# The first attention step of a hybrid decoder kernel: where its rows, keys and bias are loaded, and where its gate chain runs

## The chip, the cores and the metric

The kernel runs on one core of one Trainium2 chip. The metric is the device time of one execution in microseconds (us), and lower is better. The engines are named as in the profile: PE (TensorE, with its weight loads as PEld), DVE (VectorE), ACT (ScalarE), POOL (GpSimd) and SP (SyncE, which here only issues transfers). Each engine works through its own list of instructions in order, and waits on semaphores that other engines or transfers raise.

## The reference

One inference step of one decoder layer, for a prompt of 1024 tokens (with 16 meta tokens ahead of it) and for 8 running sequences with one new token each. In short:

```
h = layer_norm(concat(meta_tokens, x_prompt))          # 1040 rows of 1024; the kernel pads to 9 blocks of 128
q_g, k_g, v_g, r_g, lr_g, q_a, k_a, v_a, gate_a, gate_b = split(h @ w_in)
log_a = log_sigmoid(lr_g @ gk_up + gk_bias) / 16       # per head and channel
o_g = gated linear attention(q_g, k_g, v_g, log_a)     # 4 heads, a running state of 128 x 256 each
o_a = sliding-window attention(q_a, k_a, v_a)          # window 128, 16 heads on 4 key heads, relative bias, sinks
y_g = rms_norm(o_g) * gla_norm_g * silu(r_g)
merged = sigmoid(gate_a) * y_g + sigmoid(gate_b) * o_a
h1 = layer_norm(ALPHA * h + merged @ w_out)
out = layer_norm(ALPHA * h1 + hierarchical_moe(h1))    # 32 experts, top 2
```

The outputs are the rows of the prompt and of the 8 sequences, the states of the linear attention and the key and value windows.

## The kernel before

Every product is made of float32 values that are split into a high and a low part, so one product is three matmuls (x_hi by w_hi, x_hi by w_lo, x_lo by w_hi). The program is a row of stages, with a hand-written order on each engine.

**The projection stage** computes the "narrow" columns: for each of four groups g (a linear-attention head with its four query heads and one key head) five chunks c of 128 columns (q_g, k_g, two of q_a, and k_a with v_a), and the gate's log values as a sixth. A unit is one chunk for one third `tc` of the rows (3 blocks, 384 columns): 24 matmuls (lines 1987 to 1989) into one of three banks of PSUM. `evacuate` on ACT (line 1068) copies the bank to one of three `ev` tiles and stores it to `nd_dram[g, block]` by a transfer from ACT's queue (line 1070, semaphores `n_sto0` to `n_sto2`). `n_acc` counts units that PE has finished, `n_ev` those that ACT has copied out. A unit may start when the unit three before it has been copied. The last six units are group 3's chunks 3 and 4, three thirds each. The weights of a chunk pass through five pairs of `wn` tiles; for all but the first five chunks only `wn0`, `wn1` and `wn2` are used, in turn. Meanwhile SP also loads group 0's wide columns (v, r and the two gates) into the two halves of `braw`, ACT copies them to `w_hi`, and DVE makes `w_lo` (line 1423, semaphore `b_lo`).

**The attention steps** follow: 4 groups of 9 blocks, one step for each. In a step PE does, in this order: the v and r columns of the block (24 matmuls of 512 columns, lines 1947 to 1949); the scores of the block's queries with its keys (line 2045; 8 matmuls in the first step, 16 in others) and a transpose of the values (line 2050); two products on decayed keys `kk` and queries `qq` (lines 2056 and 2057); the two gate columns (24 matmuls of 512 columns, or 48 of 256 in a group's first step); the transposes of the softmaxed scores (line 2072); and the rest (lines 2079 to 2090). The block's narrow rows are the tile `nd[s]` (128 x 768, semaphore `b_nd`), its keys the tile `ka[s]` (semaphore `b_kd`), and its normed input `hT_hl[s]`, which POOL loads (line 909). The first step takes its input from `xa_hi` and `xa_lo`, which are in SBUF from the projection stage.

`kk` and `qq` need the **gate chain**: ACT takes |x|, exp and log (`gate_in`, lines 1144 to 1148), DVE makes the log-sigmoid and its running sum (`gate`, lines 1492 to 1501), ACT takes the exponentials (`gate_out`, lines 1157 to 1160), and DVE multiplies (`prepare`, lines 1506 to 1521). The softmax is: DVE adds the bias to the scores (line 1552), takes the maximum with the sink (lines 1560 to 1565), ACT takes the exponentials (lines 1203 and 1204, semaphore `b_P`).

**The order around the change.** All tiles of the attention steps lie over tiles of the projection stage, so nothing of the steps is loaded before `n_acc` has counted every unit (`stageN_done` on ACT, DVE and POOL; the same wait on SP), except the wide columns. Then SP waits until every store has landed and issues, in order: `nd` of blocks 0 and 1, `ka` of block 0 (two transfers), `sink` and `gn` (both on the semaphore `b_gn`), and the four transfers of `bias`. ACT and DVE wait for `b_gn` before the first instruction of the gate chain:

```
stageN_done(dve)
dve.wait_ge(b_gn, 32)
...
gate(0, 0, 0)
prepare(0, 0, True)
```

Behind the steps come the 8 sequences, the output projection, routing, the expert stage (192 pieces of 1 MB of weights) and the last layer norm. No instruction or order of these is touched.

Of the kernel before, what the change touches and what calls it, by code (L numbers as in the profile page):

```python
# [40 lines left out]
NB = 9  # L41
# [26 lines left out]
def upto(n):  # L68

    return n + 1 + CREDIT  # L70


def build(nc, A, R):
# [68 lines left out]
    wn34 = [[sb(s0, f"wn{u}{i}", [P, KC, P], F32R) for i in range(2)] for u in (3, 4)]  # L142
    wn = [[sb(s0, f"wn{u}{i}", [P, KC, P], F32R) for i in range(2)] for u in range(3)] + wn34
    nraw = [sb(s0, f"nraw{i}", [P, KC, P]) for i in range(3)]
# [420 lines left out]
    def _(sp):  # L565
# [108 lines left out]
        def wout_load(c):  # L674

            if c >= 2:
                sp.wait_ge(b_lo, upto(G * WIDE + 3 - c))
            sp.dma_start(raw[:, 4 + c % 2].rearrange("p (k n) -> p k n", k=2),
                         wout[:, 2 * c:2 * c + 2, :]).then_inc(w_raw[4 + c % 2], 16)

        sp.wait_ge(n_acc, len(units))
        for k in range(3):
            sp.wait_ge(n_sto[k], 16 * (len(stores) // 3))
        nd_load(0, 0, 0, 0)
        nd_load(0, 1, 1, 1)
        ka_load(0, 0, 0, 0)
        sp.dma_start(sink[:], A["sinks"][0:1, :].to_broadcast([P, HEADS])).then_inc(b_gn, 16)
        sp.dma_start(gn[:], A["gla_norm_g"][0:1, :].to_broadcast([P, DV])).then_inc(b_gn, 16)
        bias_loads(0)
        for g in range(G):  # L690
# [184 lines left out]
    def _(pool):  # L875
# [35 lines left out]
        for g in range(G):  # L911
            n0 = g * NB

            def step(n, b, s, uses, first):
# [9 lines left out]
                if first:  # L924
                    pool.wait_ge(b_va, upto(n))
                    pool.wait_ge(b_nd[s], 16 * (uses + 1))
                    pool.wait_ge(b_kd, 32 * (n + 1))
                    pool.tensor_copy(asq[:, g], nd[s][:, 2:4, 0:NS])
                    pool.tensor_copy(ska[:, g], ka[s][0:HD, 0:NS])
                    pool.tensor_copy(sva[:, g], va[s][0:NS, :]).then_inc(b_stg, 1)  # L930
# [91 lines left out]
    def _(act):  # L1022
# [103 lines left out]
        for g in range(G):  # L1126
            evacuate("gk", g, 5, 2)
        stage0_done(act)
        for u in range(5, 20):
            for tc in range(3):  # L1130
                evacuate("nd", u // 5, u % 5, tc)
            if u + 4 < 21:
                high(u + 4)
            if u in (7, 9, 11, 13):
                wide(0, (u - 7) // 2)

        stageN_done(act)
        act.wait_ge(b_gn, 32)

        def gate_in(n, s, uses):  # L1140

            wait_apart(act, b_nd[s], 16 * (uses + 1))
            wait_apart(act, b_g16, upto(n - 1))
            act.activation(ax[:], nd[s][:, 5], ACT.Abs).then_inc(b_ax, 1)
            wait_apart(act, b_ax, upto(n))
            act.activation(ax[:], ax[:], ACT.Exp, scale=-1.0).then_inc(b_ex, 1)
            wait_apart(act, b_ex, upto(n))
            act.activation(ax[:], ax[:], ACT.Ln, bias=1.0).then_inc(b_lx, 1)

        def gate_out(n, first):  # L1150
# [9 lines left out]
            act.activation(eq[:], b16[:], ACT.Exp, bias=bm[:, 1:2], scale=1.0 / TAU).then_inc(b_eq, 1)  # L1160

        def out_high(c):
            act.wait_ge(w_raw[4 + c % 2], 16 * (c // 2 + 1))
            act.wait_ge(b_gg, upto((G - 1) * NB - 1))
            act.copy(wo_hi[:, 2 * c:2 * c + 2].rearrange("p k n -> p (k n)"), raw[:, 4 + c % 2]).then_inc(b_hi, 1)

        gate_in(0, 0, 0)
        gate_out(0, True)
        for g in range(G):
# [209 lines left out]
    def _(dve):  # L1379
# [105 lines left out]

        stageN_done(dve)
        dve.wait_ge(b_gn, 32)

        def gate(n, s, uses):

            wait_apart(dve, b_nd[s], 16 * (uses + 1))
            dve.tensor_scalar(mn[:], nd[s][:, 5], 0.0, None, ALU.min).then_inc(b_mn, 1)
            wait_apart(dve, b_mn, upto(n))
# [7 lines left out]
            dve.tensor_scalar(bm[:, 1:2], b16[:, P // 2 - 1:P // 2], -1.0 / TAU, None, ALU.mult).then_inc(b_bmn, 1)  # L1501

        def prepare(n, s, first):

            if first:
                dve.tensor_scalar(gsq[:, n // NB], nd[s][:, 0, 0:NS], DK ** -0.5, None, ALU.mult)
                dve.tensor_copy(gsk[:, n // NB], nd[s][:, 1, 0:NS])
            wait_apart(dve, b_eq, upto(n))
            wait_apart(dve, b_o, upto(n - 1))
            dve.tensor_tensor(kk[:], nd[s][:, 1], ek[:], ALU.mult).then_inc(b_kk, 1)  # L1510
            if first:
                dve.wait_ge(b_kk, upto(n))
                dve.memset(kk[:, 0:PAD0], 0.0)
            dve.scalar_tensor_tensor(qq[:], nd[s][:, 0], DK ** -0.5, eq[:], ALU.mult, ALU.mult).then_inc(b_qq, 1)
            if first:
# [11 lines left out]

        gate(0, 0, 0)
        prepare(0, 0, True)
        for g in range(G):  # L1530
            n0 = g * NB
# [412 lines left out]
    def _(pe):  # L1944
# [66 lines left out]
        for g in range(G):  # L2011
            n0 = g * NB

            def step(n, s, uses, loads, first):
# [25 lines left out]
                for c in range(2):  # L2040
                    for keys in ((1 - s, s) if not first else (s,)):
                        for half in range(2):
                            r = slice(half * HD, (half + 1) * HD)
                            k0 = c * 2 * P + (P if keys == s else 0)
                            last = pe.matmul(PS[:, half, k0:k0 + P], nd[s][r, 2 + c, :], ka[keys][r, :], start=True, stop=True)  # L2045
                last.then_inc(b_sc, 1)
                wait_apart(pe, b_va, upto(n - 1))
                if isinstance(n, int) and n == 0:
                    pe.wait_ge(n_ev, len(units))
                pe.transpose(PS[:, 5, 0:HD], nd[s][HD:P, 4, :], ident[HD:P, HD:P]).then_inc(b_vt, 1)  # L2050

# [298 lines left out]
```

## Time and profile before

| | |
|---|---|
| median of 3 runs | 1905.07 us (1899.54 to 1909.24) |
| the profiled execution's own time | 1905.31 us |
| its span in the trace | 1903.4 us |
| busy, share of the span | PE 91%, PEld 77%, DVE 64%, ACT 46%, POOL 16% |
| mean granted clock of TensorE | 0.945 |
| the chain that ended last | PE 79%, issue 6%, DVE 6%, DMA 4%, SP's queue 3%, POOL 2%, ACT 1% |
| projection stage ends | 331.6 us |
| first attention step on PE | 331.4 to 356.9 us |

Times within the execution are from the span's start. "Busy" counts an instruction's whole duration; consecutive matmuls overlap, so a row's start against the next row's start tells the pace. A bracket behind an instruction is the idle time of its engine before it and what ended that; "issue" there means that the profile names no releaser. The granted clock is 1.00 where TensorE runs at 2.4 GHz and 0.50 where it runs at 1.2 GHz. "SPq" is the issue of a transfer by SP, not the transfer.

### The profile page before, as it was taken

The page shows a single profiled execution, that of the slowest core. Times are in us where ns is not written, and L with a number is a line of the kernel's source. Part 1 is how long each engine was busy: PE and PEld are TensorE (multiplying, and loading weights), DVE is VectorE, ACT ScalarE, POOL GpSimd, SP SyncE. Part 2 cuts the span into 40 slices and gives each one's busy share as a digit, 9 for nine tenths or more (in the row PEclk, how much of TensorE's full clock was granted, in tenths as well). Part 3 has the DMA queues.
Part 4 walks back from the last instruction along what each step waited for, and adds up shares of the span by engine and source line. Part 5 has one row for each costly group of instructions (what it writes and reads, how often), then busy time and mean ns, then how long its engine had stood idle before and what let it go on. Part 6 is the DMA issues. An engine that isn't in the chain of part 4 may idle for free.

```text
span 1903.4 us, 28811 instructions
## 1 busy us (share of the span) xinstructions
PE 1737.1 (91%) x9022; PEld 1465.8 (77%) x9022; DVE 1220.4 (64%) x1695; ACT 883.4 (46%) x1446; POOL 307.3 (16%) x386
## 2 busy tenths in 40 slices
PE   4899999899899999999978999379999999999955
PEld 4889999788788778878856887258888888888832
DVE  6411110577777777777753433868988988888817
ACT  4322221344445434434411122248788787777723
POOL 3200000122322232232210111010010010010025
PEclk9899999899999999999977999579999999999978
DMA  6379521434333343433359335289999999999854
GB/s 208 105 239 287 172 73 47 147 103 136 121 126 126 112 144 104 147 112 123 118 178 309 106 108 201 100 292 399 415 415 409 417 413 410 416 414 410 326 210 190
DMA packets 183312, 422.90 MB, mean 222 GB/s; under 512 B 24976, under 2 KB 123168, under 8 KB 158424
## 3 DMA queue, kind: packets, MB, share of 16 engines
q1 hardware_dynamic: 129776, 321.93, 45.9%
q0 software_dynamic: 20048, 69.06, 10.2%
q10 hardware_dynamic: 33408, 30.94, 4.6%
q8 instruction: 39, 0.64, 0.1%
q14 instruction: 41, 0.34, 0.1%
HBM read 354.83 MB, written 78.55 MB: 228 GB/s over the span
## 4 chain that ended last, share of the span: by engine, by line
PE 79%; issue 6%; DVE 6%; DMA 4%; SPq 3%; POOL 2%; ACT 1%; POOLq 0%; DVEq 0%; ACTq 0%
PE PS L1947 18%; PE PS L1948 18%; PE PS L1949 18%; PE PS L1987 3%; PE PS L1989 3%; PE PS L1988 3%; PE PS L2245 2%; SPq L630 2%; PE PS L2045 2%; PE PS L2090 1%; PE PS L2089 1%; DMA hT_hl<-hl_dram 1%; PE PS L2126 1%; PE PS L2071 1%; PE PS L2119 1%
## 5 line engine op out<-in xcount | busy, mean ns | idle before, releaser
L1816 DVE TENSOR_TENSOR wm_lo<-raw,wm_hi 128x2048 fp32r<-128x2048 f32 x192 | 434.3, 2290 | 71.4 <-ACT wm_hi L1305 66.6
L1305 ACT CAST wm_hi<-raw 128x2048 fp32r<-128x2048 f32 x192 | 363.3, 1911 | 75.4 <-PE PS L1949 46.0
L1947 PE MATMUL PS<-w_hi,hT_hl 128*128 128x512 f32 (+1 forms) x584 | 232.9, 399 | 13.6 <-DMA hT_hl<-hl_dram 7.0
L1948 PE MATMUL PS<-w_lo,hT_hl 128*128 128x512 f32 (+1 forms) x584 | 226.9, 389 | 0.0
L1949 PE MATMUL PS<-w_hi,hT_hl 128*128 128x512 f32 (+1 forms) x584 | 226.7, 388 | 0.0
L1947 PE MATMUL PS<-wm_hi,xT_hi 128*128 128x512 f32 x512 | 204.1, 399 | 2.9 <-DVE xT_lo L1878 2.9
L1949 PE MATMUL PS<-wm_hi,xT_lo 128*128 128x512 f32 x512 | 201.2, 393 | 0.0
L1948 PE MATMUL PS<-wm_lo,xT_hi 128*128 128x512 f32 x512 | 201.0, 392 | 0.0
L1987 PE MATMUL PS<-xa_hi,wn 128*128 128x384 f32 x480 | 162.7, 339 | 0.7 <-ACT ev L1068 0.4
L1988 PE MATMUL PS<-xa_lo,wn 128*128 128x384 f32 x480 | 161.8, 337 | 0.0
L1989 PE MATMUL PS<-xa_hi,wn 128*128 128x384 f32 x480 | 161.7, 337 | 0.0
L1947 PEld LDWEIGHTS PS<-w_hi,hT_hl 128*128 128x128 f32 x584 | 110.8, 190 | 37.0 <-issue 14.9
L1949 PEld LDWEIGHTS PS<-w_hi,hT_hl 128*128 128x128 f32 x584 | 110.6, 189 | 24.9
L1948 PEld LDWEIGHTS PS<-w_lo,hT_hl 128*128 128x128 f32 x584 | 111.1, 190 | 21.6
L1411 DVE TENSOR_TENSOR wn<-nraw,wn 128x1024 fp32r<-128x1024 f32 x20 | 25.1, 1253 | 157.1 <-ACT wn L1047 157.1
L1592 DVE RECIPROCAL Rt<-Et 128x512 f32<-128x512 f32 x36 | 120.7, 3352 | 3.2
L1203 ACT ACTIVATE Sc<-Sc,nmx 128x256 f32<-128x256 f32 (+1 forms) x144 | 69.9, 487 | 109.6 <-DVE nmx L1565 65.7
L1947 PEld LDWEIGHTS PS<-wm_hi,xT_hi 128*128 128x128 f32 x512 | 97.4, 190 | 22.9 <-DVE xT_lo L1878 2.8
L1949 PEld LDWEIGHTS PS<-wm_hi,xT_lo 128*128 128x128 f32 x512 | 97.1, 190 | 21.1
L1948 PEld LDWEIGHTS PS<-wm_lo,xT_hi 128*128 128x128 f32 x512 | 97.1, 190 | 19.6
L1947 PE MATMUL PS<-wm_hi,hT_hi 128*128 128x512 f32 x256 | 103.3, 404 | 4.5 <-DVE hT_lo L1896 4.5
L988 POOL CAST xi<-idx_all 128x1 uint32 (+1 forms) x33 | 20.3, 616 | 508.2 <-PE PS L2245 462.9
(340 smaller groups left out, 3404.1 us busy)
## 6 DMA issues: line engine op xcount, KB each, us to landing
raw<-in_w_gate SPq DMA_DIRECT2D x64, 1024.0 KB, 6.9
raw<-in_w_up SPq DMA_DIRECT2D x64, 1024.0 KB, 7.4
raw<-in_w_down SPq DMA_DIRECT2D x64, 1024.0 KB, 8.4
hT_hl<-hl_dram POOLq DMA_DIRECT2D x70, 512.0 KB, 5.2
braw<-in_w_in SPq DMA_DIRECT2D x16, 1024.0 KB, 6.2
obuf_dram<-yb ACTq DMA_DIRECT2D x32, 512.0 KB, 8.3
nd_dram<-ev ACTq DMA_DIRECT2D x72, 192.0 KB, 2.0
nd<-nd_dram SPq DMA_DIRECT2D x36, 384.0 KB, 3.5
```

What stands on the lines that cost most here:

```text
L630: sp.dma_start(hl_dram[b, i].rearrange("p (k n) -> p k n", k=KC), BF(t[:, b // 3, :, (b % 3) * P:(b % 3 + 1) * P])).then_inc(e_hl, 16)
L1203: act.activation(Sc[:, h, lo:], Sc[:, h, lo:], ACT.Exp, bias=nmx[:, h:h + 1], accum_out=su[:, h:h + 1])
L1305: act.copy(wm_hi[:, j], raw[:, j]).then_inc(m_hi[j // 4], 1)
L1592: dve.reciprocal(Rt[:], Et[:, 1:3]).then_inc(b_R, 1)
L1816: dve.tensor_tensor(wm_lo[:, j], raw[:, j], BF(wm_hi[:, j]), ALU.subtract).then_inc(m_lo[j // 4], 1)
L1947: pe.matmul(out, x_hi, w_hi_, start=start, stop=False)
L1948: pe.matmul(out, x_hi, w_lo_, start=False, stop=False)
L1949: return pe.matmul(out, x_lo, w_hi_, start=False, stop=stop)
L1987: pe.matmul(out, hi[:, k], xa_hi[:, tc, k], start=(k == 0), stop=False)
L1988: pe.matmul(out, hi[:, k], xa_lo[:, tc, k], start=False, stop=False)
L1989: last = pe.matmul(out, lo[:, k], xa_hi[:, tc, k], start=False, stop=(k == KC - 1))
L2045: last = pe.matmul(PS[:, half, k0:k0 + P], nd[s][r, 2 + c, :], ka[keys][r, :], start=True, stop=True)
```

## The change

- `nd_first`, a view of `braw[:, 1]` (768 columns), takes the narrow rows of group 0's block 0. `narrow(n, s)` gives it for step 0 and `nd[s]` for every other step, on POOL, ACT, DVE and PE. SP loads it in the projection stage, once the first two stores on each `ev` tile have landed and DVE has made the fourth `w_lo` piece, on the semaphore `b_nd[0]` that the load to `nd[0]` used.
- SP loads `ka` of block 0 once PE has finished the unit (3, 2, 2), six units before the last.
- After the last unit SP issues the four bias loads first, then waits for the stores, then loads `nd` of block 1, `sink` and `gn`.
- ACT's `gate_in` for step 0 stands behind the evacuation of unit (3, 3, 2), and `gate_out` behind that of (3, 4, 0). The last two evacuations follow. `stageN_done` and the wait for `b_gn` come after them, ahead of `gate_in` of step 1.
- DVE's `gate` for step 0 waits for unit (3, 2, 2) and stands ahead of `stageN_done`; the wait for `b_gn` stands behind `prepare` of step 0, ahead of the first step.
- The `wn` pairs of chunks 0 to 2 change places in SBUF, so that `ax`, `mn`, `g16`, `b16`, `eq`, `ek`, `ka` and their like lie over `wn0`, which the unit (3, 2, 2) uses last.

```diff
-    wn = [[sb(s0, f"wn{u}{i}", [P, KC, P], F32R) for i in range(2)] for u in range(3)] + wn34
+    wn = [[sb(s0, f"wn{u}{i}", [P, KC, P], F32R) for i in range(2)] for u in (2, 1, 0)][::-1] + wn34
...
+    nd_first = braw[:, 1].rearrange("p k n -> p (k n)")[:, 0:6 * P].rearrange("p (c n) -> p c n", c=6)
+    def narrow(n, s):
+        return nd_first if isinstance(n, int) and n == 0 else nd[s]
...
+        for k in range(3):
+            sp.wait_ge(n_sto[k], 32)
+        sp.wait_ge(b_lo, upto(WIDE - 1))
+        sp.dma_start(nd_first.rearrange("p c n -> p (c n)"), nd_dram[0, 0]).then_inc(b_nd[0], 16)
+        sp.wait_ge(n_acc, number[("nd", 3, 2, 2)] + 1)
+        ka_load(0, 0, 0, 0)
         sp.wait_ge(n_acc, len(units))
+        bias_loads(0)
         for k in range(3):
             sp.wait_ge(n_sto[k], 16 * (len(stores) // 3))
-        nd_load(0, 0, 0, 0)
         nd_load(0, 1, 1, 1)
-        ka_load(0, 0, 0, 0)
         sp.dma_start(sink[:], A["sinks"][0:1, :].to_broadcast([P, HEADS])).then_inc(b_gn, 16)
         sp.dma_start(gn[:], A["gla_norm_g"][0:1, :].to_broadcast([P, DV])).then_inc(b_gn, 16)
-        bias_loads(0)
...
+        stage0_done(act)
+        for u in range(5, 20):
+            for tc in range(3):
+                evacuate("nd", u // 5, u % 5, tc)
+                if u == 18 and tc == 2:
+                    gate_in(0, 0, 0)
+                if u == 19 and tc == 0:
+                    gate_out(0, True)
...
+        stageN_done(act)
+        act.wait_ge(b_gn, 32)
...
-        gate_in(0, 0, 0)
-        gate_out(0, True)
         for g in range(G):
...
-        stageN_done(dve)
-        dve.wait_ge(b_gn, 32)
...
+        dve.wait_ge(n_acc, number[("nd", 3, 2, 2)] + 1)
+        gate(0, 0, 0)
+        stageN_done(dve)
...
-        gate(0, 0, 0)
         prepare(0, 0, True)
+        dve.wait_ge(b_gn, 32)
         for g in range(G):
```

On SP, the transfers from the last weight load of the projection stage to the load of block 2's rows stood so before (with the semaphores that each waits for):

```order
L571 DMA nraw<-in_w_in 128x8x64
L661 DMA nd<-nd_dram 128x768 [waits n_sto1,n_sto2,n_sto0,n_acc]
L661 DMA nd<-nd_dram 128x768
L670 DMA ka<-nd_dram 64x128 x2
L687 DMA sink<-in_sinks 128x16
L688 DMA gn<-in_gla_norm_g 128x256
L650 DMA bias<-brow_dram 128x256 x4
L670 DMA ka<-nd_dram 64x128 [waits b_sc]
```

and stand so now:

```order
L577 DMA nraw<-in_w_in 128x8x64
L690 DMA braw<-nd_dram 128x768 [waits n_sto2,b_lo,n_sto1,n_sto0]
L676 DMA ka<-nd_dram 64x128 [waits n_acc]
L676 DMA ka<-nd_dram 64x128
L656 DMA bias<-brow_dram 128x256 [waits n_acc]
L656 DMA bias<-brow_dram 128x256 x3
L667 DMA nd<-nd_dram 128x768 [waits n_sto2,n_sto1,n_sto0]
L698 DMA sink<-in_sinks 128x16
L699 DMA gn<-in_gla_norm_g 128x256
L676 DMA ka<-nd_dram 64x128 [waits b_sc]
```

Block 0's rows and keys have left the burst behind the last unit, and the bias has moved from its end to its head.

On ACT, at the end of the projection stage, before:

```order
L1068 COPY ev<-PS 128x384 [waits n_sto1,n_acc]
L1070 DMA nd_dram<-ev 128x3x128 [waits n_ev]
L1068 COPY ev<-PS 128x384 [waits n_sto2,n_acc]
L1070 DMA nd_dram<-ev 128x3x128 [waits n_ev]
L1144 ACTIVATE ax<-nd 128x128 [waits b_nd0,c_id,b_gn,b_g16,e_hl,n_acc]
L1146 ACTIVATE ax<-ax 128x128 [waits b_ax,c_id]
L1148 ACTIVATE ax<-ax 128x128 [waits b_ex,c_id]
L1157 ACTIVATE gse<-g 128x8 [waits c_id,b_Sm,b_qq,b_e2,b_bmn]
```

and now:

```order
L1142 ACTIVATE ax<-braw 128x128 [waits c_id,b_g16,b_nd0]
L1144 ACTIVATE ax<-ax 128x128 [waits b_ax,c_id]
L1146 ACTIVATE ax<-ax 128x128 [waits b_ex,c_id]
L1078 COPY ev<-PS 128x384 [waits n_sto0,n_acc]
L1080 DMA nd_dram<-ev 128x3x128 [waits n_ev]
L1155 ACTIVATE gse<-g 128x8 [waits c_id,b_Sm,b_qq,b_e2,b_bmn]
L1156 ACTIVATE ek<-b,bm 128x128
L1157 ACTIVATE ebm<-bm 128x1
L1158 ACTIVATE eq<-b,bm 128x128
L1078 COPY ev<-PS 128x384 [waits n_sto1,n_acc]
L1080 DMA nd_dram<-ev 128x3x128 [waits n_ev]
L1142 ACTIVATE ax<-nd 128x128 [waits b_nd1,c_id,b_gn,b_g16,e_hl,n_acc]
```

The seven instructions of step 0's gate have moved ahead of the last evacuations, and the wait for `b_gn` now stands on step 1's gate.

On DVE, the instructions from the first of the gate chain to the bias add, now:

```order
L1501 TENSOR_SCALAR mn<-braw 128x128 [waits b_nd0,c_id,n_acc]
L1505 TENSOR_TENSOR g<-mn,ax 128x128 [waits b_lx,c_id,b_eq,b_mn]
L1519 TENSOR_SCALAR gsq<-braw 128x8 [waits e_hl,n_acc]
L1523 TENSOR_TENSOR kk<-braw,ek 128x128 [waits c_id,b_o,b_eq]
L1527 SCALAR_TENSOR_TENSOR qq<-braw,eq 128x128
L1565 SCALAR_TENSOR_TENSOR Sc<-PS,bias 128x2x128 [waits c_id,b_pt,b_sc,b_bi,b_gn]
```

The instructions stand in the same order as before; the wait for `b_gn` has moved from the first (`mn`) to the last (`Sc`), and the last unit is waited for by `gsq` and no longer by `mn`.

## Rows read from the trace of the kernel before

**Rows 1.** Chain that ended last, 331 to 347 us: start us, us, what
```profile
331.62 0.49 ACT ev L1068
332.13 1.97 DMA nd_dram<-ev
334.19 4.91 DMA nd<-nd_dram
```
**Rows 2.** Timeline of PE: start us, us, instruction, xcount [idle before <-releaser]
```profile
336.65 0.39 PE L1949 MATMUL PS<-w_hi,xa_lo 128*128 128x512 f32 x1
341.11 1.22 PE L2045 MATMUL PS<-ka,nd 64*128 64x128 f32 x8 [4.07 <-issue]
346.18 0.77 PE L2056 MATMUL PS<-qq,kk 128*128 128x128 f32 x2 [3.74 <-issue]
346.81 0.56 PE L1947 MATMUL PS<-w_hi,xa_hi 128*128 128x256 f32 x1
350.77 0.28 PE L1947 MATMUL PS<-w_hi,xa_hi 128*128 128x256 f32 x1
354.36 0.60 PE L2072 MATMUL PS<-ident,Sc 128*128 128x128 f32 x4
356.91 0.48 PE L1947 MATMUL PS<-w_hi,hT_hl 128*128 128x512 f32 x1
362.68 1.16 PE L2045 MATMUL PS<-ka,nd 64*128 64x128 f32 x16
364.18 0.48 PE L1947 MATMUL PS<-w_hi,hT_hl 128*128 128x512 f32 x1
```
**Rows 3.** Stretches: us, busy (x) of PE, PEld, DVE, ACT, POOL, PEclk, DMA share, GB/s
```profile
340.00:341.00 1.00, 0.00 (x0) 0.00 (x0) 0.00 (x0) 0.00 (x0) 0.00 (x0) 0.73 1.07 358
350.00:354.00 4.00, 4.00 (x32) 4.00 (x32) 0.93 (x4) 2.06 (x11) 0.00 (x0) 0.91 0.14 55
```
**Rows 4.** Timeline of SP, issues after the last unit
```profile
334.19 0.82 SPq L661 DMA_DIRECT2D nd<-nd_dram  x2
...
336.90 0.55 SPq L688 DMA_DIRECT2D gn<-in_gla_norm_g  x1
337.50 1.86 SPq L650 DMA_DIRECT2D bias<-brow_dram  x4
```
**Rows 5.** Timelines of DVE, ACT and POOL in the first step
```profile
341.48 0.23 DVE L1492 TENSOR_SCALAR mn<-nd 128x128 f32<-128x128 f32 x1 [44.02 <-DMA gn<-in_gla_norm_g]
...
346.69 0.76 DVE L1552 SCALAR_TENSOR_TENSOR Sc<-PS,bias 128x256 f32<-128x256 f32 x2
...
351.08 0.19 ACT L1204 ACTIVATE es<-sk 128x4 f32<-128x4 f32 x1
...
342.31 1.04 POOL L920 COPY bias<-bias 128x1024 f32<-128x1024 f32 x1 [8.87 <-DMA bias<-brow_dram]
```
**Rows 6.** Timelines of DVE and ACT in the projection stage, and ACT's gate
```profile
260.61 2.29 DVE L1423 TENSOR_TENSOR w_lo<-braw,w_hi 128x2048 fp32r<-128x2048 f32 x1 [0.58 <-ACT w_hi L1078]
...
323.31 0.48 ACT L1068 COPY ev<-PS 128x384 f32<-128x384 f32 x1 [3.68 <-PE PS L1989]
...
341.44 0.31 ACT L1144 ACTIVATE ax<-nd 128x128 f32<-128x128 f32 x1 [9.34 <-DMA gn<-in_gla_norm_g]
```
**Rows 7.** Transfers, 333.6 to 337.4 us: all packets; SP's queue (q1)
```profile
DMA packets 352, 1.13 MB, mean 297 GB/s; under 512 B 42, under 2 KB 74, under 8 KB 352
...
q1 hardware_dynamic: 26, 0.08, 6.0%
```
**Rows 8.** Transfers, 337.4 to 341.7 us: all packets
```profile
DMA packets 1294, 1.45 MB, mean 338 GB/s; under 512 B 292, under 2 KB 1060, under 8 KB 1294
```
**Rows 9.** Another wait of PE (timeline), and the stretches behind it
```profile
478.94 0.47 PE L1947 MATMUL PS<-w_hi,hT_hl 128*128 128x512 f32 x1 [2.37 <-issue]
...
480.00:480.50 0.50, 0.50 (x4) 0.41 (x3) 0.50 (x2) 0.00 (x0) 0.40 (x1) 0.91 0.00 0
483.50:484.00 0.50, 0.50 (x3) 0.41 (x2) 0.00 (x0) 0.00 (x0) 0.37 (x1) 0.68 0.00 0
```

More of the change, by code:

```diff
@@ L927, in step @@
                     pool.wait_ge(b_kd, 32 * (n + 1))
-                    pool.tensor_copy(asq[:, g], nd[s][:, 2:4, 0:NS])
+                    pool.tensor_copy(asq[:, g], narrow(n, s)[:, 2:4, 0:NS])
                     pool.tensor_copy(ska[:, g], ka[s][0:HD, 0:NS])
@@ L1127, in _ @@
             evacuate("gk", g, 5, 2)
[L1128 to L1138, printed above, removed]
         def gate_in(n, s, uses):
@@ L1143, in gate_in @@
             wait_apart(act, b_g16, upto(n - 1))
-            act.activation(ax[:], nd[s][:, 5], ACT.Abs).then_inc(b_ax, 1)
+            act.activation(ax[:], narrow(n, s)[:, 5], ACT.Abs).then_inc(b_ax, 1)
             wait_apart(act, b_ax, upto(n))
@@ L1160, in gate_out @@
             act.activation(eq[:], b16[:], ACT.Exp, bias=bm[:, 1:2], scale=1.0 / TAU).then_inc(b_eq, 1)
+        stage0_done(act)
[6 more added lines that the diff above has]
+                    gate_out(0, True)
+            if u + 4 < 21:
+                high(u + 4)
+            if u in (7, 9, 11, 13):
+                wide(0, (u - 7) // 2)
+        stageN_done(act)
+        act.wait_ge(b_gn, 32)
         def out_high(c):
@@ L1484, in _ @@
                 wide(0, (u - 7) // 2)
-        stageN_done(dve)
-        dve.wait_ge(b_gn, 32)
         def gate(n, s, uses):
             wait_apart(dve, b_nd[s], 16 * (uses + 1))
-            dve.tensor_scalar(mn[:], nd[s][:, 5], 0.0, None, ALU.min).then_inc(b_mn, 1)
+            dve.tensor_scalar(mn[:], narrow(n, s)[:, 5], 0.0, None, ALU.min).then_inc(b_mn, 1)
             wait_apart(dve, b_mn, upto(n))
@@ L1501, in gate @@
             dve.tensor_scalar(bm[:, 1:2], b16[:, P // 2 - 1:P // 2], -1.0 / TAU, None, ALU.mult).then_inc(b_bmn, 1)
+        dve.wait_ge(n_acc, number[("nd", 3, 2, 2)] + 1)
+        gate(0, 0, 0)
+        stageN_done(dve)
         def prepare(n, s, first):
             if first:
-                dve.tensor_scalar(gsq[:, n // NB], nd[s][:, 0, 0:NS], DK ** -0.5, None, ALU.mult)
-                dve.tensor_copy(gsk[:, n // NB], nd[s][:, 1, 0:NS])
+                dve.tensor_scalar(gsq[:, n // NB], narrow(n, s)[:, 0, 0:NS], DK ** -0.5, None, ALU.mult)
+                dve.tensor_copy(gsk[:, n // NB], narrow(n, s)[:, 1, 0:NS])
             wait_apart(dve, b_eq, upto(n))
             wait_apart(dve, b_o, upto(n - 1))
-            dve.tensor_tensor(kk[:], nd[s][:, 1], ek[:], ALU.mult).then_inc(b_kk, 1)
+            dve.tensor_tensor(kk[:], narrow(n, s)[:, 1], ek[:], ALU.mult).then_inc(b_kk, 1)
             if first:
@@ L1513, in prepare @@
                 dve.memset(kk[:, 0:PAD0], 0.0)
-            dve.scalar_tensor_tensor(qq[:], nd[s][:, 0], DK ** -0.5, eq[:], ALU.mult, ALU.mult).then_inc(b_qq, 1)
+            dve.scalar_tensor_tensor(qq[:], narrow(n, s)[:, 0], DK ** -0.5, eq[:], ALU.mult, ALU.mult).then_inc(b_qq, 1)
             if first:
@@ L2044, in step @@
                             k0 = c * 2 * P + (P if keys == s else 0)
-                            last = pe.matmul(PS[:, half, k0:k0 + P], nd[s][r, 2 + c, :], ka[keys][r, :], start=True, stop=True)
+                            last = pe.matmul(PS[:, half, k0:k0 + P], narrow(n, s)[r, 2 + c, :], ka[keys][r, :], start=True, stop=True)
                 last.then_inc(b_sc, 1)
@@ L2049, in step @@
                     pe.wait_ge(n_ev, len(units))
-                pe.transpose(PS[:, 5, 0:HD], nd[s][HD:P, 4, :], ident[HD:P, HD:P]).then_inc(b_vt, 1)
+                pe.transpose(PS[:, 5, 0:HD], narrow(n, s)[HD:P, 4, :], ident[HD:P, HD:P]).then_inc(b_vt, 1)
                 wait_apart(pe, b_qq, upto(n))
```

## The prediction

> **What bounds the kernel now.** I read the page first: PE is busy 91% of the span and carries 79% of the chain that ended last, so only what keeps PE waiting, or slows its clock, costs time. The change touches one place, the passage from the projection stage to the first attention step. There I read the chain of waits, then PE's timeline, then the timelines of the engines that PE waits for, and last the transfers.
>
> The chain of waits [rows 1] leaves PE when the last unit is done: ACT evacuates it (331.62, 0.49 us), the store takes 1.97 us, and SP issues the rows' load at 334.19. PE has work of its own meanwhile, the v and r columns of step 0, whose last matmul starts at 336.65 and ends at 337.04. Then it stands still twice [rows 2]: 4.07 us until the rows and keys have landed (scores at 341.11), and 3.74 us after the scores until the gate chain has given `qq` (346.18). The first wait also costs clock: the granted clock falls between 340 and 341 and is back only during 350 to 354 [rows 3]. So 18 of the 48 gate matmuls run at 1.2 GHz (346.81 to 350.77, 0.22 us apart), and the other 30 at 2.4 GHz (350.77 to 354.36, 0.12 apart) [rows 2]. From 354.36 to the next step at 356.91 PE has no wait. This passage is on the path: behind it PE is busy nearly without a gap.
>
> **The parts of the change, and what each costs.**
>
> *Rows and keys of block 0, early.* Two waits gate the rows' load. The fourth `w_lo` piece is done at 260.61 + 2.29 = 262.9 [rows 6], and the first two stores on each `ev` tile are far older. SP has no other work then, so the load goes out at about 263. Here such a load took 4.91 us [rows 1], so it is there by 268, over 50 us before ACT asks for it. The keys wait for the unit (3, 2, 2), six units before the end. Units end 4.16 us apart (evacuations at 323.31 and, two later, at 331.62 [rows 1, 6]), so that is 331.6 - 25 = 306.6; they too are there in time. PE's first wait is gone, and with it the clock's fall. SP stands in two waits more, but nothing is queued behind them that could go earlier.
>
> *The gate chain, early.* ACT's three instructions follow the evacuation of unit (3, 3, 2), one unit ahead of 323.31 and so at about 319.2 [rows 6], and take about 1.1 us; DVE's part and ACT's four exponentials follow before 326. I cost this at nothing. Its cover: ACT idles 3.68 us before each evacuation [rows 6], and a unit waits only for the copy of the unit three before it. The last unit needs only the copy of (3, 3, 2), which stands ahead of the gate chain. So even a late gate chain would hold back stores, not matmuls. `prepare` waits for the last unit, runs from 331.6 to about 333 on a DVE that idles, and `qq` is there 4 us before PE asks. PE's second wait is gone.
>
> *PE's own work, at full clock.* Scores at 337.04. In step 1, 16 score matmuls, the transpose and the two products take 364.18 - 362.68 = 1.50 us; the 16 alone take 1.16 [rows 2], so with 8 it is 1.50 - 0.58 = 0.92. The 48 gate matmuls at 0.12 are 5.76. So the softmax's transposes could start at 337.04 + 0.92 + 5.76 = **343.7**, against 354.36: 10.6 us earlier.
>
> *What is late next: the softmax.* These transposes wait for ACT's exponentials. From the bias add on DVE at 346.69 to the last of ACT's row at 351.08 + 0.19 it takes 4.58 us [rows 5]; with 0.1 for the handing over, 4.7. The bias add now waits for the scores (about 337.7), for the bias, and for `b_gn`, which has moved onto it. The bias is issued first now and is no limit. `gn` is the last transfer of the burst, and it decides. Behind that wait is queued all of DVE's step 0 (scores, maximum, `At`, the gate of step 1), and ACT's own step 0 waits for the same semaphore.
>
> *When `gn` lands.* SP's order after the stores at 334.19 is now `nd` of block 1 (0.41 us of issue), `sink` (0.58) and `gn`, issued at about 335.2 instead of 336.90 [rows 4]. It is issued early, but into a full queue: before, it was issued at 336.90 and released DVE at 341.48 [rows 4, 5], 4.6 us later, behind all that came before it. So I count bytes. Ahead of `gn` and with it are now the input of step 1 (two of 512 KB), the bias (512 KB), one `nd` (384 KB), `sink` and `gn` (136 KB): 2.1 MB after 333.6. Before, the transfers moved 1.13 MB up to 337.4 [rows 7] and then ran at 338 GB/s [rows 8]. So 1.13 MB are there by 337.4, and the other 0.97 MB take 2.9 us more: 340.3. The bias starts in a stretch in which little moved; I take 0.4 off, 339.9. From the last packet to the release it took 0.6 us before (packets end at 341.7, POOL's bias copy starts at 342.31 [rows 5, 8]). So `gn` is there at **340.5**. The bounds: not before 335.2 + 1.97 = 337.2 (the store's time, for a transfer of about its size, alone [rows 1]), not after the 341.4 of before, since less is ahead of it.
>
> The Trainium skill (DMA: Bandwidth & Descriptors, Anatomy of one DMA) puts a single software-issued transfer at about 2.0 us plus its bytes at 436 GB/s. That would be 2.3 us for `gn`, landing at 337.5, and by it the sum would be the 10.6 us of PE's own work. Its own row speaks against that here, with 4.6 us in the full queue.
>
> **The sum.** Transposes at 340.5 + 4.7 = 345.2 instead of 354.36: 9.2 us earlier, with a wait of 1.5 us on PE from 343.7. The 2.55 us from there to step 1 stay. From step 1 on every load waits for something of the step before, so all shifts together. POOL's copy of block 0's rows, SP's load of block 2 and the 1 MB wide load come 4 to 5 us earlier with the scores, and stay ahead of their use. The profiled execution took 1905.31 us; 1905.3 - 9.2 = **1896.1 us**. It stands 0.24 us above the median of the three runs, so nothing is to be corrected. The gain is 0.48%. About 0.5%, that is 9.5 us, is what a measurement of this kernel can tell from no change, so the forecast stands just inside the line. Ends of `gn`'s term: at 339.0 or sooner PE's own work decides (gain 10.6), at 341.4 it is 354.36 - 346.1 = 8.3.
>
> **The rivals.**
>
> *A, `gn` comes early.* If the queue drains faster than before (hT's packets were the slow ones: 297 GB/s against 338 [rows 7, 8]), PE never waits: gain 10.6, 1894.7 us. For it: it need be only 1.5 us earlier. Against: the bytes. Chance 0.17.
>
> *B, the new wait costs clock.* A wait of 2.37 us at another place was followed by half clock [rows 9]: at 0.91 of 480.0 to 480.5 it fell at about 480.4, and at 0.68 of 483.5 to 484.0 it was back at about 483.8. That is 3.4 us, of which half is lost: 1.7 us. The wait forecast here is 1.5 us, shorter than any in my rows behind which the clock fell, and longer than none. Gain 9.2 - 1.7 = 7.5, 1897.8 us. The same time comes out if `gn` is 1.7 us later. Chance 0.20.
>
> *C, the gain is given back.* The passage is shorter, but a later stage that is held by transfers takes the gain away: up to all of it, 1905 us. Against: each later load waits for a step, and none in the projection stage or before it reaches past this passage. Chance 0.08.
>
> *D, slower than before.* The bias loads now go out before the last store's data has gone (332.1 to 334.1 [rows 1]), and `nd` of block 1, `sink` and `gn` wait for that store. SP's queue was itself held off: issued at 334.19, it had moved 0.08 MB by 337.4 [rows 4, 7]. If the store is held off in this way until those have drained, `gn` goes out late and DVE stands before the bias add. It decides from the point where `gn` lands after 354.36 - 4.7 = 349.7, which is 15.5 us after the store landed before; each us beyond is one us lost. At 352, say, the kernel takes 1907.6. Against: the store was the first on the engines, and all the bytes together need 7 us. A store 3 us late would only halve the distance to B. Chance 0.05.
>
> **How the numbers follow.** The forecast (gain 8.3 to 10) has 0.50, A 0.17, B 0.20, C 0.08, D 0.05. The mechanism gives 1894.7 to 1897.8. Runs of the same kernel lay from 1899.54 to 1909.24, so a median of a few moves by 2 or 3 us; C and D are outside for the most part. Range 1892 to 1901. Faster by over 0.5% takes nearly all of A, two fifths of the forecast's 0.50 and a little of B: 0.40. Slower by over 0.5% takes D: 0.05. The rest, 0.55, is within 0.5%.
>
> **What would show it.** In the changed kernel the scores should follow the v and r columns with no wait, at full clock, and `qq` should be there before the scores. PE should stand once, 1 to 2 us ahead of the softmax's transposes, at about 343.7, with DVE's bias add released by `gn` at about 340.5. Granted clock 1.00 throughout, or it is B. Step 1 should start at about 347.7 instead of 356.91. I am wrong in the size if `gn` lands well off 340.5, and in the mechanism if PE still waits before the scores or before `qq`, if an evacuation holds up a unit, or if the 9 us are gone by the end of the first group.

## The result, and the profile after

The changed kernel is faster: 1900.55 us against 1909.72 us (medians of 20 runs each; those of the kernel before are the three above and 17 more). The medians lie 9.2 us apart; the ratio, which leaves out one slow run of each kernel (4746.88 and 2166.03 us), is 0.9964, with a 95% interval of 0.9951 to 0.9977. That is 7 us, between 4 and 9. Two later comparisons gave 0.9973 [0.9955, 0.9991] and 0.9974 [0.9958, 0.9991].

The page of the changed kernel says of the chain that ended last:

```profile
PE 83%; DVE 5%; issue 5%; DMA 3%; POOL 2%; ACT 1%; POOLq 0%; SPq 0%; DVEq 0%; ACTq 0%
```

PE had 79% before. This can't be read as an effect of the change: four points of the span are some 75 us, and in second profiles the kernel before has 82% and the changed kernel 79%. What the change did has to be read from the stage itself. The timeline of PE in the first step (start us, us, instruction, count, idle time before it), to be read against [rows 2]:

```profile
337.00 0.71 PE L2058 MATMUL PS<-ka,braw 64*128 64x128 f32 x8
...
337.70 0.49 PE L2069 MATMUL PS<-qq,kk 128*128 128x128 f32 x2
...
338.06 0.36 PE L1960 MATMUL PS<-w_hi,xa_hi 128*128 128x256 f32 x1
...
345.84 0.63 PE L2085 MATMUL PS<-ident,Sc 128*128 128x128 f32 x4 [1.80 <-issue]
...
348.46 0.48 PE L1960 MATMUL PS<-w_hi,hT_hl 128*128 128x512 f32 x1
```

Both waits are gone: the scores start at 337.00 (341.11 before), the products on `kk` at 337.70 (346.18). The gate matmuls run from 338.06, all at full clock. One wait is new: 1.80 us before the softmax's transposes. Step 1 starts at 348.46 instead of 356.91.

What that wait is for stands in the timelines of SP, DVE and ACT:

```profile
331.65 1.82 SPq L656 DMA_DIRECT2D bias<-brow_dram  x4
335.22 0.32 SPq L667 DMA_DIRECT2D nd<-nd_dram  x1
...
336.19 0.49 SPq L699 DMA_DIRECT2D gn<-in_gla_norm_g  x1
...
332.29 0.23 DVE L1527 SCALAR_TENSOR_TENSOR qq<-braw,eq 128x128 f32<-128x128 f32 x1
...
341.15 0.75 DVE L1565 SCALAR_TENSOR_TENSOR Sc<-PS,bias 128x256 f32<-128x256 f32 x2 [8.11 <-DMA gn<-in_gla_norm_g]
...
320.23 0.31 ACT L1142 ACTIVATE ax<-braw 128x128 f32<-128x128 f32 x1 [0.57 <-ACT ev L1078]
...
323.34 0.48 ACT L1078 COPY ev<-PS 128x384 f32<-128x384 f32 x1 [1.99 <-PE PS L2002]
...
345.55 0.19 ACT L1216 ACTIVATE es<-sk 128x4 f32<-128x4 f32 x1
```

The gate chain runs from 320.23, the next evacuation is on time at 323.34, and `qq` is made at 332.29, over 5 us before PE asks. The bias add stands 8.11 us for `gn`, which was issued at 336.19 (336.90 before, [rows 4]) and released DVE at 341.15 (341.48 before, [rows 5]): a third of a microsecond earlier, no more. SP waited for the last store until 335.22, against 334.19 before.

From here on the **passage** is the time from step 0's first matmul to step 1's first, on PE: 25.48 us before, 17.00 us here. The table splits each profiled span at three points of PE: step 0's first matmul, step 1's first, and the first matmul behind the attention steps (from the timelines; rows of one kernel are separate executions).

| kernel | to step 0 | passage | steps 1 to 35 | the rest |
|---|---|---|---|---|
| before | 331.43 | 25.48 | 622.34 | 924.15 |
| before, again | 334.43 | 25.61 | 625.14 | 924.92 |
| changed | 331.46 | 17.00 | 619.14 | 923.60 |
| changed, again | 331.91 | 18.20 | 621.23 | 924.06 |
| changed, third | 330.75 | 19.08 | 624.18 | 924.79 |
| rows early alone | 332.37 | 24.77 | 621.97 | 924.89 |
| gate chain late | 334.97 | 17.15 | 621.17 | 925.11 |
| bias last | 330.98 | 17.78 | 623.82 | 928.42 |
| bias first alone | 335.21 | 26.84 | 618.82 | 923.93 |
| gn behind the keys | 331.09 | 22.95 | 624.39 | 924.67 |
| gn behind the wide load | 334.25 | 24.89 | 621.30 | 924.96 |
| gn first | 331.13 | 19.77 | 621.72 | 923.88 |
| gn first, again | 335.17 | 19.71 | 620.77 | 924.75 |
| POOL's load late | 331.06 | 15.71 | 623.66 | 923.77 |
| gn first, POOL's load late | 332.30 | 15.13 | 621.38 | 924.89 |
| the same, again | 334.68 | 14.99 | 620.91 | 925.82 |
| before, POOL's load late | 334.57 | 25.29 | 621.95 | 924.79 |

Two readings. First, the two profiled spans of before and changed differ by 12.2 us, and only 8.5 of these are the passage; the steps give 3.2, and they vary between 619 and 625 us in all kernels alike. Second, the kernels with a short passage do not have longer steps for it. A scatter of 6 us could hide one or two that are handed back, but not the whole gain. The 928.42 us of the rest in "bias last" come from one execution, and no other row has anything like it; their cause is open.

### The profile page after: what moved, and what is told of

It reads as the page before. It is cut to its first block, busy times and chain, and to the rows that moved or that the text cites. A ratio compares the mean times of both kernels' runs of the same rounds, so it can differ in the third digit from the quotient of the medians.

```text
span 1891.2 us, 28813 instructions
## 1 busy us (share of the span) xinstructions
PE 1732.2 (92%) x9022; PEld 1461.3 (77%) x9022; DVE 1219.5 (64%) x1695; ACT 883.5 (47%) x1446; POOL 307.4 (16%) x386
## 4 chain that ended last, share of the span: by engine, by line
PE 83%; DVE 5%; issue 5%; DMA 3%; POOL 2%; ACT 1%; POOLq 0%; SPq 0%; DVEq 0%; ACTq 0%
PE PS L1960 18%; PE PS L1961 18%; PE PS L1962 18%; PE PS L2000 4%; PE PS L2002 4%; PE PS L2001 4%; PE PS L2258 2%; PE PS L2058 2%; PE PS L2103 1%; PE PS L2102 1%; DMA hT_hl<-hl_dram 1%; PE PS L2139 1%; PE PS L2084 1%; PE PS L2132 1%; PE PS L2085 1%
```

## The experiments

The first theory was that of the prediction: the bytes of the burst set `gn`'s landing, and `gn` sets the passage. The rivals were that a part of the change does the work alone, that another chain holds PE, and that the order of the loads or who issues them matters more than their bytes. Each edit is to the changed kernel unless it says otherwise. Where no ratio is given, the kernel was executed once, and what counts is its trace.

**Rows and keys early, all else as before.** SP's order after the last unit is `nd`, `sink`, `gn`, `bias`, and the gate chain stands behind the wait for `b_gn`, on ACT and on DVE.

```diff
         sp.wait_ge(n_acc, len(units))
-        bias_loads(0)
...
+        bias_loads(0)
         for g in range(G):
...
-                if u == 18 and tc == 2:
-                    gate_in(0, 0, 0)
-                if u == 19 and tc == 0:
-                    gate_out(0, True)
...
         act.wait_ge(b_gn, 32)
+        gate_in(0, 0, 0)
+        gate_out(0, True)
...
-        dve.wait_ge(n_acc, number[("nd", 3, 2, 2)] + 1)
+        stageN_done(dve)
+        dve.wait_ge(b_gn, 32)
         gate(0, 0, 0)
-        stageN_done(dve)
...
         prepare(0, 0, True)
-        dve.wait_ge(b_gn, 32)
```

> Only the rows and keys of block 0 go early; SP's order after the last unit (nd of block 1, sink, gn, bias last), the gate chain and its wait for gn stand as before. The passage is counted from step 0's first matmul to step 1's first: 25.48 us before, 16.99 in the changed kernel. Theory (a wait that is removed uncovers the next; gn's landing holds the gate chain): PE's wait before the scores is gone, gn lands at about 339.3, qq comes 4.6 us later at 343.9, PE stands some 6 us before the products on kk, the clock falls, passage 23.2 us (2.3 less than before). Rival (each of the two waits was worth its own length): passage 25.5 - 4.1 - 1.7 for the clock = 19.7 us.

Measured: 24.77 us. The timeline of PE:

```profile
346.32 0.77 PE L2066 MATMUL PS<-qq,kk 128*128 128x128 f32 x2 [7.61 <-issue]
```

The first wait is gone and the second has grown from 3.74 to 7.61 us. So the rival is refuted: of the two waits the first was worth nearly nothing alone (0.7 us). The granted clock fell as it had before (0.50 from 341 us on). The theory's direction holds; its 23.2 was too hopeful, since `gn` released DVE 9.0 us into the passage and not 7.9.

**The gate chain behind the last evacuation, without the wait for `gn`.**

```diff
-                if u == 18 and tc == 2:
-                    gate_in(0, 0, 0)
-                if u == 19 and tc == 0:
-                    gate_out(0, True)
...
         stageN_done(act)
+        gate_in(0, 0, 0)
+        gate_out(0, True)
         act.wait_ge(b_gn, 32)
...
-        dve.wait_ge(n_acc, number[("nd", 3, 2, 2)] + 1)
+        stageN_done(dve)
         gate(0, 0, 0)
-        stageN_done(dve)
```

> The changed kernel, but step 0's gate chain stands again behind the last evacuation, without the wait for gn. Theory (not its place among the evacuations, but that it need no longer wait for gn, is what matters): the chain starts on ACT at 332.5, takes 4.6 us, qq is there at 337.2, just before PE asks at 337.7; passage 17.0 us, as in the changed kernel (within 0.3). Rival (the early place is needed): PE waits before the products on kk, by 1 us or more, and the passage grows by as much.

Measured: 17.15 us. Timelines of DVE and PE:

```profile
340.37 0.23 DVE L1524 SCALAR_TENSOR_TENSOR qq<-braw,eq 128x128 f32<-128x128 f32 x1
...
341.25 0.49 PE L2066 MATMUL PS<-qq,kk 128*128 128x128 f32 x2
```

`qq` is made at 340.60 and PE uses it at 341.25 with no wait. With the run above, this says where the second wait went: with the rows early, the chain need only be free of `gn`. Its place among the evacuations adds nothing to the passage, only slack. The chain freed of `gn` with the rows as late as before was not run.

**Bias first alone, in the kernel before.**

```diff
         sp.wait_ge(n_acc, len(units))
+        bias_loads(0)
         for k in range(3):
             sp.wait_ge(n_sto[k], 16 * (len(stores) // 3))
         nd_load(0, 0, 0, 0)
...
-        bias_loads(0)
```

> The kernel before with one edit: SP issues the bias first after the last unit, all else as before. Theory (bytes): the bias pushes the rows of block 0 back by 0.52 MB, 1.0 to 1.5 us, the last store takes 1 us more, and gn lands about 1 us later; passage 26.5 us, about 1 us longer than before. Rival (the bias is what holds the softmax): no longer than before, 25.5 us or less.

Measured: 26.84 us, 1.4 us longer than before. The store took SP until 3.72 us into the passage instead of 2.76, and the rows and keys landed later. This third part of the change costs time by itself.

**Bias last.**

```diff
-        bias_loads(0)
         for k in range(3):
             sp.wait_ge(n_sto[k], 16 * (len(stores) // 3))
         nd_load(0, 1, 1, 1)
...
+        bias_loads(0)
         for g in range(G):
```

> The changed kernel, but SP issues the bias after gn, as before. Theory (bytes: the same 2.1 MB have to land before the bias add, in whichever order): gn lands at about 339.5 but the bias at 340.9, DVE's bias add starts there, passage 16.7 to 17.3 us; the last store, with no bias beside it, takes 2.0 us again and not 3.0. Rival (bias as the first load is worth something by itself): the bias add starts at 342 or later, passage 18 us or more.

Measured: 17.78 us; SP's `nd` is issued 2.77 us into the passage, so it is the bias that held the store. DVE is now released by the bias, 10.48 us in (9.69 in the first profile of the changed kernel):

```profile
341.46 0.76 DVE L1565 SCALAR_TENSOR_TENSOR Sc<-PS,bias 128x256 f32<-128x256 f32 x2 [8.89 <-DMA bias<-brow_dram]
```

Outside the range given by 0.5 us, but inside the three profiles of the changed kernel (17.0 to 19.1). Whether bias first or last is better can't be told from this.

**`gn` later**, in two doses: behind the keys of block 1, and behind the 1 MB wide load too.

```diff
-        sp.dma_start(sink[:], ...).then_inc(b_gn, 16)
-        sp.dma_start(gn[:], ...).then_inc(b_gn, 16)
...
                 ka_load(g, b, s, n0 + b)
+                if g == 0 and b == 1:
+                    sp.dma_start(sink[:], ...).then_inc(b_gn, 16)
+                    sp.dma_start(gn[:], ...).then_inc(b_gn, 16)
```

> The changed kernel, but sink and gn are issued behind the keys of block 1 (about 3 us later, at 339 to 340 instead of 335.6 to 336.7). Theory (gn's landing sets the bias add, and with it PE's wait, one for one): gn releases DVE at about 342.3 instead of 341.15, PE's wait before the softmax's transposes grows from 1.8 to 3.0 us, passage 18.2 us. Rival (PE's wait is set by another chain): wait and passage unchanged, 17.0 us.

> The changed kernel, but sink and gn are issued behind the keys of block 1 and the 1 MB wide load. Theory (one for one, and clock on top once PE stands long): gn releases DVE at about 345, PE's wait is about 5.7 us, the granted clock falls to 0.50 in or after it, and costs 1 to 2 us more: passage 22 us. Rival (one for one only): clock stays 1.00, passage 20.9 us. Rival (transfers overlap, the wide load is not ahead of gn): passage 18.2 us as with sink and gn behind the keys alone.

Measured: 22.95 and 24.89 us. That `gn` sets the passage is confirmed; my times for it were not. Issued 3 us later, `gn` released DVE 13.77 us into the passage, 4.1 later than in the changed kernel. PE's timeline, and the stretches (us, busy of PE, PEld, DVE, ACT, POOL, granted clock, DMA share, GB/s):

```profile
349.54 1.09 PE L2086 MATMUL PS<-ident,Sc 128*128 128x128 f32 x4 [5.87 <-ACT es L1217]
...
345.00:346.00 1.00, 0.00 (x0) 0.00 (x0) 0.77 (x3) 0.82 (x3) 0.00 (x0) 1.00 0.26 92
346.00:347.00 1.00, 0.00 (x0) 0.00 (x0) 0.96 (x2) 0.92 (x3) 0.00 (x0) 0.83 0.08 27
349.00:350.00 1.00, 0.46 (x3) 0.49 (x4) 0.26 (x3) 0.99 (x6) 0.00 (x0) 0.50 0.84 240
```

PE stood from 343.67 to 349.54, and the clock fell in the midst of it, near 346.7. PE's wait grew by 4.07 us and the passage by 5.95; the difference, 1.9 us, is the half clock. With the wide load ahead as well, `gn` is issued 1.1 us later and releases DVE 1.5 us later, at 15.29 us in. So a megabyte issued ahead of it on the same queue cost 0.4 us beside its issue. That it was nearly as much in the way when it stood behind is my reading; no run shows it.

**`gn` first.**

```diff
         sp.wait_ge(n_acc, len(units))
+        sp.dma_start(sink[:], ...).then_inc(b_gn, 16)
+        sp.dma_start(gn[:], ...).then_inc(b_gn, 16)
         bias_loads(0)
```

> The changed kernel, but sink and gn are the first loads after the last unit, ahead of the bias. Theory: gn no longer decides; the bias, issued 1.1 us later than in the changed kernel (where it had landed by 338.9), lands at about 339.5 and DVE starts the bias add there; PE's wait falls from 1.8 to 0.4 us or less, passage 15.4 us, and the kernel is 10 us faster than before (ratio 0.9947). Rival (something else holds DVE and ACT, the rows of block 1 or the whole burst): passage stays at 17.0 us.

> The kernel with sink and gn first, second profile. Theory: its late bias (released DVE at 10.3 us into the passage, 7 us after its issue) came from being issued next to POOL's 1 MB transfer and comes again within 1 us; passage 17 to 20 us. Rival (a chance event of that one execution): bias landed by 8.5 us, passage 15.4 us as first expected.

Measured: 19.77 and 19.71 us, ratio 0.9992 [0.9975, 1.0010]. This broke the theory of the bytes: nothing was added, and the bias, issued 0.9 us later than in the changed kernel, landed 2.8 us later in the passage (10.2 us in and not 7.4, by POOL's copy of it). The timelines of SP and DVE, and a stretch:

```profile
332.20 2.16 SPq L656 DMA_DIRECT2D bias<-brow_dram  x4
336.33 0.32 SPq L667 DMA_DIRECT2D nd<-nd_dram  x1
...
341.44 0.76 DVE L1565 SCALAR_TENSOR_TENSOR Sc<-PS,bias 128x256 f32<-128x256 f32 x2 [8.73 <-DMA bias<-brow_dram]
...
347.00:348.00 1.00, 1.00 (x5) 0.88 (x4) 0.48 (x1) 0.71 (x2) 0.00 (x0) 0.50 0.90 316
```

The bias add starts 10.31 and 10.14 us in, which is within what the changed kernel itself shows (9.69 to 10.89). The passage is longer than 17 or 18 us because the clock fell behind PE's wait in both profiles. The ratio says less than the passage: 5.8 us would be 0.9970, just outside its interval. What took the rest is open.

The queues during the burst, first in the changed kernel from 335.2 to 337.4 us (q0 is POOL's, q1 SP's, q10 ACT's; packets, MB, share of the 16 engines):

```profile
q0 software_dynamic: 122, 0.48, 60.8%
q1 hardware_dynamic: 87, 0.09, 26.1%
```

then in the kernel with `gn` first, from 335 to 337 us:

```profile
q0 software_dynamic: 86, 0.35, 60.4%
q1 hardware_dynamic: 94, 0.09, 17.9%
q10 hardware_dynamic: 184, 0.09, 15.1%
```

POOL's queue carries the 1 MB input of step 1 in packets of 3.9 KB (0.48 MB in 122), SP's the bias and `gn` in packets of 1.0 KB. In the first stretch the two moved 122 and 87 packets, but POOL's moved five times the bytes. The Trainium skill (DMA: Bandwidth & Descriptors, Queues, rings and completion order) says that an engine goes round the queues it has work for packet by packet. The trace agrees only roughly: 122 to 87 here, and 86 to 94 to 184 on the three queues in the second stretch. The new theory: while POOL's transfer is in flight, which is needed only at step 1, SP's small packets get the smaller part of the bytes, and that sets `gn`'s landing.

**POOL's load late**, in the changed kernel:

```diff
             def step(n, b, s, uses, first):
+                if isinstance(n, int) and n == 0:
+                    pool.wait_ge(b_bi, 16 * HPG)
                 if not (isinstance(n, int) and n == G * NB - 1):
                     hT_load((b + 1) % NB if isinstance(b, int) else b + 1, 1 - s, n + 1)
```

> The changed kernel with one edit: POOL issues the 1 MB input of step 1 only when the bias has landed. Theory (that transfer takes the transfer engines from SP's small loads, and so sets gn's landing): gn releases DVE at 7.3 to 8 us into the passage instead of 9.7, PE waits less than 0.5 us, passage 15.1 to 15.6 us, ratio 0.9948. Rival (the sum of the bytes, or the store held by the bias, sets gn's landing): passage 16.5 us or more.

Measured: 15.71 us, ratio 0.9963 [0.9943, 0.9982]. Timelines of DVE and PE:

```profile
339.46 0.76 DVE L1567 SCALAR_TENSOR_TENSOR Sc<-PS,bias 128x256 f32<-128x256 f32 x2 [6.82 <-DMA gn<-in_gla_norm_g]
...
344.15 0.63 PE L2087 MATMUL PS<-ident,Sc 128*128 128x128 f32 x4 [0.48 <-issue]
```

`gn` releases DVE 8.40 us into the passage (9.69, 10.89 and 10.10 in the changed kernel), a little behind what was expected, and PE waits 0.48 us. So POOL's transfer is a cause. Held back, it also takes a megabyte out of the burst, so this run doesn't tell the size of its packets from its bytes or its queue; no run changes the packets alone. SP's `nd` still goes out 3.75 us in, so the store is held by the bias, not by POOL's transfer.

**`gn` first and POOL's load late.** Both edits together.

> As the kernel with sink and gn first, and POOL issues the 1 MB input of step 1 only when the bias has landed. Theory: the small loads land by 336.5, DVE starts the bias add right behind the scores at 337.8, PE waits nowhere in step 0, passage 15.0 us, ratio 0.9945; the input of step 1 lands by 342, before 346.4 where it is used. Rival (the input of step 1 comes too late): a wait of PE at step 1's first matmul, passage 16 us or more.

> The kernel with sink and gn first and POOL's transfer behind the bias, second profile and second ratio. Theory: passage 15.0 to 15.3 us again, since no load of the burst decides; ratio 0.9945 (0.9949 measured). Rival: passage varies by over 0.5 us here too.

Measured: 15.13 and 14.99 us, ratios 0.9949 [0.9931, 0.9966] and 0.9958 [0.9939, 0.9976]. Timelines of DVE and PE in the first profile:

```profile
338.96 0.76 DVE L1567 SCALAR_TENSOR_TENSOR Sc<-PS,bias 128x256 f32<-128x256 f32 x2 [5.07 <-DMA bias<-brow_dram]
...
344.75 0.62 PE L2087 MATMUL PS<-ident,Sc 128*128 128x128 f32 x4
```

PE has no wait in step 0. The same order of SP's loads that gave 19.7 us beside POOL's transfer gives 15.1 without it: 2.9 us are PE's wait, the rest the half clock behind it. This is the fastest version here: 8 to 10 us below the kernel before. Timed beside the third runs of the changed kernel (1902.22 us, 12 runs), its second set gave 1898.91 us (10 runs). That is 3.3 us less, as the passages of 19.08 and 14.99 us would have it, but the intervals of the two ratios overlap, so the times alone do not show it.

**POOL's load late, in the kernel before** (there behind `b_gn`).

> The kernel before with one edit: POOL issues the 1 MB input of step 1 only when sink and gn have landed. Theory (the same transfer delayed the rows, the keys and gn in the kernel before): the scores start about 7.2 us into the passage instead of 9.7, gn lands 2 us earlier, and PE's second wait stays or grows to 5 us; passage 23 us, ratio 0.9988. Rival: passage within 0.5 us of 25.5.

Measured: 25.29 us, ratio 1.0005 [0.9989, 1.0021]. A miss, and within the rival's 0.5 us of 25.5: PE's first wait fell from 4.07 to 1.90 us, but `gn` released DVE only 1.0 us earlier, the gate chain took 5.3 us and not 4.6 (one of its DVE instructions 1.40 us and not 0.64), and the second wait took the rest. The gate chain behind `gn`, not the rows, was the longer path before.

**The two kernels once more.**

> The changed kernel itself, once more, with its ratio and a second profile. Theory (the passage is where the time comes from, and it repeats): passage 16.7 to 17.5 us, ratio 0.9955, that is 8.5 us of 1905. The waits of 2 us and more in the later steps fall elsewhere or have another length than in the first profile, which is why single executions spread by 5 us and more. Rival (the passage itself varies, with PE's wait growing past 2.5 us and the clock falling as in the kernel with gn first): passage 18.5 us or more.

> The changed kernel, third profile. Theory (the landing of gn varies while the 1 MB input of step 1 moves beside it, nothing is given back later): passage between 16.9 and 18.5 us, gn's release of DVE 9.6 to 11 us into it; from step 1 to the end of the attention steps 619 to 624 us as in every other profile; ratio 0.9955 to 0.9970. Rival (given back): that stretch is 625 us or more.

> The kernel before itself, for a second profile. Theory: passage 25.2 to 25.8 us again; the waits of 2 us in the later steps differ in place or length from the first profile. Rival: the passage itself moves by over 1 us.

Measured: the kernel before 25.61 us (25.48 the first time), the changed kernel 18.20 and 19.08 us (17.00). The steps took 621.2 and 624.2 us in the changed kernel and 625.1 in the kernel before. "Given back" is not seen; the passage of the changed kernel does vary, by 2 us, and both times it came out longer than I expected. In the second profile `gn` came 1.2 us later. In the third it came only 0.4 us later, PE stood 2.19 us, and then the clock fell:

```profile
345.54 0.63 PE L2085 MATMUL PS<-ident,Sc 128*128 128x128 f32 x4 [2.19 <-issue]
346.00 1.10 PE L2092 MATMUL PS<-vr,kd 128*128 128x256 f32 x2
...
349.83 0.48 PE L1960 MATMUL PS<-w_hi,hT_hl 128*128 128x512 f32 x1
```

and its stretches:

```profile
346.00:348.00 2.00, 2.00 (x7) 1.64 (x6) 1.45 (x3) 0.72 (x2) 0.00 (x0) 0.51 0.16 65
349.00:350.00 1.00, 1.00 (x8) 1.00 (x8) 1.00 (x1) 0.00 (x0) 0.00 (x0) 0.76 0.00 0
```

From the transposes to step 1 it took 4.29 us instead of 2.62: 1.7 us for the half clock.

## Why the prediction was right or wrong

- **Rows and keys early, scores without a wait, no fall of the clock there:** right. Scores at 337.00, forecast 337.04.
- **The gate chain costs nothing among the evacuations, and `qq` is there before PE asks:** right. What I did not see is that the place adds nothing either; freeing the chain from `gn` was enough (17.15 us).
- **PE's own work allows 343.7:** right. The last gate matmul starts at 343.76, and the kernel that has no wait left takes 15.0 to 15.1 us.
- **The softmax is next, through `gn` and the bias add:** right, with 4.7 us from the bias add to PE's transposes (341.15 to 345.84).
- **`gn` lands at 340.5:** the term of the sum that was mis-sized. It released DVE at 341.15, and in two more profiles 1.2 and 0.4 us later still in the passage. Two things were wrong in it. I let the store land as before, while the bias beside it held it by 1.0 us, and `gn` was issued at 336.19 and not at 335.2. And I counted bytes as if it did not matter whose they were. The rate was about right, with 2.21 MB moved between 333.6 and 340.5 where I needed 2.1, but `gn` released DVE only at 341.15. With POOL's megabyte held back it came 1.3 to 2.5 us earlier in the passage.
- **The sum, 9.2 us:** 8.5 us in the profile that stood beside it, 7.3 and 6.4 in the other two, 7.4 on average, or 0.39%. The three ratios say 5.0 to 6.9 us, and every one of their intervals holds 7.4. That the first profile came out 8.5, so near to 9.2, was in part luck.
- **Rival B, the clock falls in the new wait:** I set it beside the forecast as another case, with 0.20. It came in one profile of three, at 1.7 us as worked out. It is no other case but a share of the same one: with it and with `gn` later, the mean is 7.4 us.
- **Rivals A, C and D** did not come, C to within the scatter of the steps. D's mechanism did, at a small size: the last store is held off by the loads issued beside it, by 1.0 us with the bias alone and by 2.4 us with `gn` ahead of it.
- **From the sum to the chances:** this is the step that failed outright. The sum stood at 9.2 us, 0.48%. I then took it that a measurement of this kernel can tell only about 0.5%, 9.5 us, from no change, and so made "within 0.5%" the likeliest, at 0.55, against 0.40 for "faster by over 0.5%". No row gave that 0.5%. Twenty runs of each kernel told 0.36% from no change, with an interval of 0.13% (2.5 us) to each side, 0.9951 to 0.9977. The kernel did get faster, as the sum had said and the chances had not. The absolute median is 1900.55, at the upper end of my range, chiefly since the kernel before has a median of 1909.72 over 20 runs and not the 1905.07 of the first three.
- **The 2.0 us plus bytes** that the Trainium skill (DMA: Bandwidth & Descriptors, Anatomy of one DMA) gives for one transfer issued by GpSimd, by estimate 2.3 us for `gn`, which SP issues: measured 5.0 us from issue to release in the changed kernel, and 3.8 us with POOL's transfer held back. In a full queue the trace's own 4.6 us was the better guide.

What stays open is why the landing of `gn` moves by 1.2 us between executions of one program, and what it is in POOL's transfer that holds SP's loads: its large packets, its bytes or its queue. Whether bias first or bias last is better once POOL's load is late was not run.

## What to carry to other kernels

When two waits stand behind each other, price them together: removing the first alone gave 0.7 of 25.5 us, since the second grew by what the first gave up. Free a chain from waits on data that it doesn't use (here `gn`) before moving it elsewhere; once the rows were early, that was the part that counted. Where a burst of small loads is waited for, look for a large transfer from another queue that isn't needed yet, and issue it behind them: 17 to 19 us became 15.7, and 15.0 to 15.1 with `gn` first as well. And take the smallest change that can be told from none out of measured runs, not from a round figure.

## What the runs showed of the hardware that was not expected

- SP's queue, with packets of 1.0 KB, got few bytes beside POOL's, with packets of 3.9 KB: in the same 2.2 us 0.09 MB in 87 packets, against 0.48 MB in 122. With `gn` first, the bias loads of 128 KB landed 3.7 us after their issue (median) without POOL's transfer and 7.0 us beside it. Issued 0.9 us sooner, as in the changed kernel, they took 2.7 us with the same transfer behind them.
- After nearly the same wait of PE the clock fell in one execution and not in another: 2.19 us with a fall (changed kernel, third profile), 2.58 us without (bias last), 3.00 us without (changed kernel, second), 2.94 and 2.85 us with (`gn` first, both profiles).
- The projection stage has two paces at a granted clock of 1.00 throughout. The stretch from 200 to 330 us holds 752 matmuls in some executions and 737 in others of the same program (the kernel before shows both), and the stage ends between 331 and 335 us. That moves a run by 3 to 4 us, half of what this change is worth; why is open. Two profiles, of the changed kernel and of the second one of the kernel before:

```profile
200.00:330.00 130.00, 130.00 (x752) 130.00 (x751) 17.85 (x16) 30.49 (x49) 0.00 (x0) 1.00 0.34 101
```

```profile
200.00:330.00 130.00, 130.00 (x737) 130.00 (x736) 16.68 (x11) 28.23 (x41) 0.00 (x0) 1.00 0.32 96
```
